# Output projection: column chunks 1 and 2 as one 2 x 2 x 2 block product with seven half-size multiplications

**Profile.** How to read it: one execution, slowest core, us unless ns; L and a number is a source line. 1 busy time by engine, 2 the same in 40 slices (tenths; PEclk the granted TensorE clock), 3 DMA queues, 4 the chain that set the end, 5 groups by cost and what they waited for, 6 DMA issues and landing times.

```text
span 896.1 us, 16341 instructions
## 1 busy us (share of the span) xinstructions
PE 889.6 (99%) x6218; PEld 837.2 (93%) x6218; DVE 639.2 (71%) x984; ACT 422.4 (47%) x658; POOL 260.6 (29%) x464
## 2 busy tenths in 40 slices
PE   9999999999999999999999999999999999999997
PEld 8888999999999999999999999999999988888886
DVE  5686777877787778687868786869686877425465
ACT  4444455545554555555455555455545553113211
POOL 1201515052515251534234333423342310000033
PEclk9999999999999999999999999999999999999999
DMA  8822667775768586858685777586757843542333
GB/s 307 304 93 93 125 197 155 223 158 161 160 220 172 154 167 212 179 143 179 207 181 140 185 205 183 130 192 167 173 134 194 295 156 123 197 162 99 136 124 111
DMA packets 51852, 154.57 MB, mean 172 GB/s; under 512 B 9312, under 2 KB 11360, under 8 KB 51568
## 3 DMA queue, kind: packets, MB, share of 16 engines
q0 software_dynamic: 22112, 62.45, 34.0%
q1 hardware_dynamic: 25296, 82.59, 26.2%
q10 hardware_dynamic: 4416, 9.18, 2.8%
HBM read 137.37 MB, written 13.15 MB: 168 GB/s over the span
## 4 chain that ended last, share of the span: by engine, by line
PE 96%; DVE 2%; DMA 0%; ACT 0%; issue 0%; SPq 0%; DVEq 0%; ACTq 0%
PE proj L1445 76%; PE att L1445 20%; DMA w_raw<-w_in_tiles_dram 0%; DVE w_split L980 0%; DVE w_split L964 0%; DVE scratch L1117 0%; DVE big L1437 0%; DVE scratch L1152 0%; ACT scratch L746 0%; DVE scratch L1100 0%; DVE x_extra L1268 0%; DVE last_stats L1423 0%; DVE operands L1095 0%; DVE proj L1051 0%; DVE scratch L1137 0%
## 5 line engine op out<-in xcount | busy, mean ns | idle before, releaser
L653 ACT ACTIVATE w_split<-w_raw 128x1024 fp32r<-128x1024 f32 x196 | 207.5, 1059 | 229.7 <-PE proj L1445 216.2
L964 DVE TENSOR_TENSOR w_split<-w_raw,w_split 128x1024 fp32r<-128x1024 f32 x196 | 238.5, 1220 | 106.2 <-ACT w_split L653 105.2
L1445 PE MATMUL proj<-w_split,xg_split 128*128 128x256 f32 (+1 forms) x1792 | 281.6, 303 | 0.0
L1445 PEld LDWEIGHTS proj<-w_split,xg_split 128*128 128x128 f32 x1792 | 254.8, 191 | 13.0
L1445 PE MATMUL proj<-xg_split,w_split 128*128 128x256 f32 (+1 forms) x1648 | 253.1, 296 | 0.4 <-DVE w_split L1289 0.4
L1445 PEld LDWEIGHTS proj<-xg_split,w_split 128*128 128x128 f32 x1648 | 230.0, 192 | 8.2 <-issue 0.6
L563 POOL DMA_DIRECT2D scratch<-scratch x240 | 119.7, 600 | 37.3 <-DVE scratch L1152 34.4
L1445 PE MATMUL proj<-sums_low,w_split 128*128 128x256 f32 x448 | 126.8, 283 | 0.0
L1445 PE MATMUL proj<-w_split,sums_low 128*128 128x256 f32 x448 | 126.7, 283 | 0.0
L586 POOL DMA_DIRECT2D w_raw<-w_in_tiles_dram x84 | 74.0, 886 | 140.9 <-DVE w_split L964 112.2
L1445 PE MATMUL att<-w_split,xg_split 128*128 128x512 f32 x432 | 99.9, 389 | 0.0
(11 more groups left out here) (154 smaller groups left out, 767.7 us busy)
## 6 DMA issues: line engine op xcount, KB each, us to landing
w_raw<-w_in_tiles_dram SPq DMA_DIRECT2D x98, 512.0 KB, 4.3
w_raw<-w_in_tiles_dram POOLq DMA_DIRECT2D x84, 512.0 KB, 5.4
w_raw<-w_out_tiles_dram SPq DMA_DIRECT2D x32, 512.0 KB, 3.3
bias_by_distance<-bias_lines POOLq DMA_DIRECT2D x8, 640.0 KB, 6.1
scratch<-scratch POOLq DMA_DIRECT2D x128, 40.0 KB, 2.7
bias<-bias_by_distance POOLq DMA_DIRECT2D x8, 512.0 KB, 4.1
x_res<-in_x_dram ACTq DMA_DIRECT2D x4, 1024.0 KB, 6.2
big<-x_cols_dram SPq DMA_DIRECT2D x7, 512.0 KB, 9.0
```

The costliest lines, as they stand in the source:

```text
L653: nc.scalar.activation(split_view(a, 0), pair_raw(a), ACT.Copy).then_inc(w_hi, 1)
L964: nc.vector.tensor_tensor(split_view(a, 1), pair_raw(a), split_view(a, 0).bitcast(F32), ALU.subtract).then_inc(w_ready, 1)
L1445: return nc.tensor.matmul(dst, lhsT, rhs, start=start, stop=stop, skip_group_check=True)
```

**Timings so far.**

| | before |
|---|---|
| time, median of 3 (lowest to highest) | 898.2 us (898.13 to 898.57) |
| profiled execution: its own time / its span | 898.09 us / 896.1 us |
| busy: PE / PEld / DVE / ACT / POOL | 889.6 / 837.2 / 639.2 / 422.4 / 260.6 us |
| share of the chain that ended last: PE | 96% |
| 780 to 800 us of the span, busy: PE / DVE / ACT / POOL | 20.00 / 6.19 / 3.99 / 0.00 us |
| granted TensorE clock there | 1.00 |

**Task.**

```python
def diff_attention(u, w_in, w_out, ...):
    proj = u @ w_in
    ...
    o = rms_norm(o, subln_g) * (1.0 - lam_init)
    o = merge_blocks(o)
    return (o * jax.nn.silu(z)) @ w_out
...
h = layer_norm(DN_ALPHA * h + diff_attention(h, w_in_0, w_out_0, ...), ln_g_0, ln_b_0)
```

**Change tried.** Chunks 1 and 2 are taken together: rows, k-tiles and columns are each halved, so that the product of 2 x 2 blocks with 2 x 2 blocks is made of seven products (`step` 0 to 6). Each product has four units (`j`), and a unit works on half the rows: 2 x 2 x 3 = 12 matmuls of 512 columns. So the order is chunk 0 (units 0 to 6 and 11), the products (7 to 10 and 12 to 35), then chunk 3 (36 to 43).

- The sums of weight blocks arise in the raw buffers: GpSimd's queue adds one tile to another that was split before (`accum_op=ALU.add`). A second set of four raw buffers lies in `scratch`.
- Four sums of blocks of `g`, for each half of the k-tiles, are made by VectorE in place and split like `g`.
- Products that go into several blocks of the result are copied out of PSUM and added by ScalarE, VectorE and GpSimd; chunks 1 and 2 get their residuals from that (`residual_from`). The rows of chunk 0 stay in `x_res` until ScalarE moves them.
- The last pair's gated heads are turned as those of the other pairs, by one VectorE transpose and sixteen small transfers of GpSimd's queue, in place of sixteen VectorE transposes.
- LayerNorm's gain and offset are loaded after the products' last split, not after chunk 1's loads.

The core of the diff:

```diff
+        def product_unit(step, j):
+            return RING + 3 + j if step == 0 else 2 * RING + RING * step + j
...
+            load_second(2, 2, RING + 2)
+            sp.wait_ge(g_ready, 2 * PAIRS)
+            load_second(3, 2, RING + 3)
+            for j in range(RING):
+                sp.wait_ge(w_ready, ready_count(product_unit(4, j)))
+                load_second(j, 1, RING + j)
+            for m in range(RING):
+                load_out(LATE + m, product_unit(5, m), CHUNKS - 1, m)
+            for m in range(RING, OQ):
+                load_out(LATE + m, LATE + m - RING, CHUNKS - 1, m)
+            sp.wait_ge(w_ready, ready_count(product_unit(6, RING - 1)))
+            sp.dma_start(ln_g_all, ln_g.unsqueeze(0).to_broadcast([P, D])).then_inc(ln_loaded, 16)
+            sp.dma_start(ln_b_all, ln_b.unsqueeze(0).to_broadcast([P, D])).then_inc(ln_loaded, 16)
...
+            def add_out(step, dst, done, c, i):
+                for j in range(RING):
+                    pool.wait_ge(w_ready, ready_count(product_unit(step, j)))
+                    tile = c * OQ + i + j
+                    pool.dma_start(dst(j), w_out_tiles[tile * P:(tile + 1) * P, :], accum_op=ALU.add
+                                   ).then_inc(done(j), 16)
...
+            add_out(0, lane_buffer, lane_added, 2, 0)
+            add_out(1, out_raw_second.__getitem__, second_added.__getitem__, 2, 0)
+            add_out(2, lane_buffer, lane_added, 2, RING)
+            add_out(3, lane_buffer, lane_added, 1, RING)
+            kept_fifth_out, kept_sum_out = kept_products[:, 0], kept_products[:, 1]
+            pool.wait_ge(out_fifth_kept, 1)
+            pool.wait_ge(out_sum_kept, 1)
+            nc.gpsimd.tensor_tensor(bias[:], bias[:], kept_fifth_out, ALU.add).then_inc(out_first_more, 1)
+            pool.wait_ge(out_first_more, 1)
+            nc.gpsimd.tensor_tensor(kept_fifth_out, kept_fifth_out, kept_sum_out, ALU.subtract).then_inc(out_fifth_less, 1)
+            pool.wait_ge(res_scaled, 1)
+            pool.wait_ge(out_fifth_less, 1)
+            nc.gpsimd.tensor_tensor(x_res[:, 0:2], x_res[:, 0:2], kept_fifth_out, ALU.add).then_inc(res_added, 1)
+            nc.gpsimd.tensor_tensor(x_res[:, 2:4], x_res[:, 2:4], kept_sum_out, ALU.subtract).then_inc(res_added, 1)
+            pool.wait_ge(out_first_less, 1)
+            pool.wait_ge(res_scaled, 2)
...
+            def split_out(u):
+                wait_out_raw(act, u)
+                if u < LATE:
+                    act.wait_ge(quarter_done, TOTAL + u - LEAD)
+                elif u < LATE + RING:
+                    act.wait_ge(quarter_done, TOTAL + product_unit(5, 0))
+                else:
+                    act.wait_ge(quarter_done, TOTAL + u - LEAD - RING)
+                nc.scalar.activation(out_split_view(u, 0), out_raw_view(u), ACT.Copy).then_inc(w_hi, 1)
...
+            def g_sum_hi_of(q, i):
+                act.wait_ge(g_summed, G_SUMS.index((q, i)) + 1)
+                if i == 0:
+                    act.wait_ge(scores_done, PAIRS * ST)
+                elif i == 1:
+                    act.wait_ge(g_sum_ready, 4)
+                elif i == 2:
+                    act.wait_ge(quarter_done, TOTAL + product_unit(2, 0))
+                nc.scalar.activation(g_sum(q, i, 0), g_sum_raw(q, i), ACT.Copy).then_inc(g_sum_hi, 1)
+            def keep_first_out():
+                act.wait_ge(quarter_done, TOTAL + PLAIN_LAST)
+                act.wait_ge(w_ready, ready_count(PLAIN_LAST))
+                nc.scalar.activation(bias[:], out_region(0), ACT.Copy).then_inc(out_first_kept, 1)
+            def keep_fifth_out():
+                act.wait_ge(quarter_done, TOTAL + product_unit(3, 0))
+                nc.scalar.activation(kept_products[:, 0], out_region(2), ACT.Copy).then_inc(out_fifth_kept, 1)
+            def move_first():
+                act.wait_ge(quarter_done, TOTAL + product_unit(4, 0))
+                act.wait_ge(stats_ready, ST)
+                nc.scalar.activation(r_rows[:, :, 0:NC], x_res[:], ACT.Copy).then_inc(first_moved, 1)
+                act.wait_ge(first_moved, 1)
...
+                    g_split_hi(G_STEPS[u])
+                for t in SPLITS_AT[u]:
+                    split_out(t)
+                if u < PRODUCTS[0]:
+                    last_late_steps(u)
+                if u == 5:
+                    load_res(act, 0)
+                if u in G_STEPS and u >= PRODUCTS[0]:
+                    last_g_copy()
+                    g_split_hi(G_STEPS[u])
+                for q, i in G_SUM_SPLITS_AT.get(u, ()):
+                    g_sum_hi_of(q, i)
+                if u == PLAIN_LAST:
+                    keep_first_out()
+                if u == product_unit(3, 0):
+                    keep_fifth_out()
+                if u == product_unit(4, 0):
+                    move_first()
+                if u == product_unit(4, 2):
+                    act.wait_ge(res_loaded, 32)
+                    nc.scalar.activation(x_res[:], x_res[:], ACT.Copy, scale=ALPHA).then_inc(res_scaled, 1)
+                if u == product_unit(5, 2):
+                    act.wait_ge(res_added, 2)
+                    load_res(act, 1)
+                if u == product_unit(6, 1):
+                    act.wait_ge(other_loaded, 16)
+                    nc.scalar.activation(res_other, res_other, ACT.Copy, scale=ALPHA).then_inc(res_scaled, 1)
+                if u == product_unit(6, 3):
+                    act.wait_ge(r_ready, 2 * ST)
+                    load_res(act, CHUNKS - 1)
+            act.wait_ge(res_added, 3)
+            act.dma_start(x_last, x[0, (ST - 1) * P:ST * P, (CHUNKS - 1) * NC:D]).then_inc(last_x_loaded, 16)
+            act.wait_ge(last_x_loaded, 16)
...
+            def g_sum_of(q, i):
+                a12, a21 = g_sum_raw(q, 3), g_sum_raw(q, 2)
+                a11, a22 = g_sum_raw(q, 1), g_sum_raw(q, 0)
+                if i == 0:
+                    dve.wait_ge(g_split, SK * (q + 1))
+                    nc.vector.tensor_tensor(a22, a21, a22, ALU.subtract).then_inc(g_summed, 1)
+                elif i == 2:
+                    nc.vector.tensor_tensor(a21, a21, a11, ALU.subtract).then_inc(g_summed, 1)
+                elif i == 1:
+                    dve.wait_ge(g_summed, G_SUMS.index((q, 0)) + 1)
+                    nc.vector.tensor_tensor(a11, a22, a11, ALU.subtract).then_inc(g_summed, 1)
+                else:
+                    dve.wait_ge(g_summed, G_SUMS.index((q, 1)) + 1)
+                    nc.vector.tensor_tensor(a12, a12, a11, ALU.add).then_inc(g_summed, 1)
+            def g_sum_lo_of(q, i):
+                dve.wait_ge(g_sum_hi, G_SUM_SPLITS.index((q, i)) + 1)
+                if i == 0:
+                    dve.wait_ge(av_done, PAIRS * ST)
+                nc.vector.tensor_tensor(g_sum(q, i, 1), g_sum_raw(q, i), g_sum(q, i, 0).bitcast(F32),
+                                        ALU.subtract).then_inc(g_sum_ready, 1)
             def residual(c, s):
...
+            def out_sum():
+                dve.wait_ge(out_first_kept, 1)
+                dve.wait_ge(quarter_done, TOTAL + product_unit(4, 0))
+                nc.vector.tensor_tensor(kept_products[:, 1], out_region(3), bias[:], ALU.add).then_inc(out_sum_kept, 1)
+            def out_less():
+                dve.wait_ge(out_first_more, 1)
+                dve.wait_ge(quarter_done, TOTAL + product_unit(5, 0))
+                nc.vector.tensor_tensor(bias[:], bias[:], out_region(4), ALU.subtract).then_inc(out_first_less, 1)
+            def residual_from(c, s):
+                if c == 2:
+                    dve.wait_ge(quarter_done, TOTAL + product_unit(5, 0))
+                    dve.wait_ge(res_added, s // 2 + 1)
+                    dve.wait_ge(first_moved, 1)
+                    res, bank, n = x_res[:, s], out_region(1 if s < 2 else 4)[:, s % 2], ST + s + 1
+                else:
+                    dve.wait_ge(quarter_done, TOTAL + LATE)
+                    dve.wait_ge(*((res_scaled, 2) if s < 2 else (res_added, 3)))
+                    res, bank, n = res_other[:, s], out_region(0 if s < 2 else 5)[:, s % 2], 2 * ST + s + 1
+                dst = r_rows[:, s, c * NC:(c + 1) * NC]
+                nc.vector.tensor_tensor(dst, res, bank, ALU.add).then_inc(r_ready, 1)
+                dve.wait_ge(r_ready, n)
+                nc.vector.bn_stats(stats[:, s, c], dst).then_inc(stats_ready, 1)
+            for u in range(LATE + 1):
+                if u in G_STEPS and u < PRODUCTS[0]:
+                    g_split_lo(G_STEPS[u])
+                for t in SPLITS_AT[u]:
+                    split_out(t)
+                if u < PRODUCTS[0]:
+                    last_late_steps(u)
+                if u in G_STEPS and u >= PRODUCTS[0]:
+                    g_split_lo(G_STEPS[u])
+                for q, i in G_SUMS_AT.get(u, ()):
+                    g_sum_of(q, i)
+                for q, i in G_SUM_SPLITS_AT.get(u, ()):
+                    g_sum_lo_of(q, i)
```

(215 more changed lines are left out.)

160 lines of the change are left out of this document (64 added, 96 removed).

**Effect.** Faster: a run takes 0.67% less time than it did.

| | before | after |
|---|---|---|
| median (lowest to highest) | 898.2 us (898.13 to 898.57) | 892.44 us (891.34 to 892.75) |
| ratio, 95% interval | | 0.9933 (0.9916 to 0.9950) |
| profiled execution: its time / its span | 898.09 / 896.1 us | 891.34 / 889.5 us |
| busy DVE / ACT / POOL | 639.2 / 422.4 / 260.6 us | 673.1 / 448.0 / 298.6 us |

The kernel is faster by 5.8 us, not by 9.9 us, and 892.44 lies just above the range; the profiled execution, at 891.34, lies inside it. TensorE's granted clock is 1.00.

A forecast was written before the change was run, and what follows sets the result against it. The prediction took TensorE to set the time: 898.2 us before, less 10.9 us of matmuls, plus 1 us of waits, gives 888.3 us, between 886.8 and 892.0 us.

The forecast's parts named there:

- the size of the saving: Chunks 1 and 2: seven block products need 336 matmuls in place of 384, taking 10.9 us off TensorE.
- units 8 to 15: Tightest stretch: VectorE needs 26 us, TensorE 24.5 us; a lag of 2 to 3 us stays hidden.
- I allow 1 us of waits there and in all: Steps 5 and 6: GpSimd's additions hold back VectorE's residuals, with splits in order behind them; 1 us for all waits.
- The wait that it named: Steps 5 and 6: VectorE's residuals wait for GpSimd's additions, within the 1 us allowed for all waits.
- a lead of 8 us: Units 8 to 15: weight splits run three units, 8 us, ahead of TensorE.

**Why the prediction was right on the saving and wrong on the waits.**

**Main cause.** The seven products do take 10.88 us of matmuls off TensorE. In the profiled execution 4.13 us of that come back as waits in the last product, because float32 additions on GpSimd and VectorE's weight splits hold each other up for whole instructions. GpSimd's third and fourth addition stretched a pair of splits to 5.95 us, where a pair takes 2.36 us alone, and the fifth stretched the split of that product's last unit to 2.10 us from 1.21. The first two additions stretched a pair as much, but cost no time: VectorE would have waited there for ScalarE anyway. With GpSimd's additions cut to 8 of 512 columns (most of these sums left out) and everything else kept, the second pair was ready 3.1 us earlier after the start of step 5 and the last split 4.0 us earlier, the waits were gone, and the kernel took 888.01 us in place of 892.44.

**Right: the size of the saving.** The forecast was 48 matmuls of 512 columns at 0.227 us, 10.9 us. Steps 1 to 5 each last 10.88 us without a gap, and with the waits removed the kernel took 888.0 us, 10.3 us under the kernel before (898.36 us on that chip). In that run's profile the matmuls behind the attention insert, ahead of the products, start 0.97 us later than in the kernel before; why is open.

**Right: units 8 to 15.** The forecast held that VectorE may fall 2 to 3 us behind there unseen. VectorE did fall behind: a split whose high part ScalarE had finished at 775.56 us was begun at 778.52, 3.0 us later. Even so TensorE has no gap from the first product to the end of step 5, although accumulating transfers landed in 8.1 us and not in the 5.4 us of the input projection.

**Wrong: "I allow 1 us of waits there and in all".** This term for steps 5 and 6 was mis-sized: it is 4.13 us in the profiled execution. The forecast saw GpSimd's additions as something that VectorE's residuals wait for, and gave them no price on VectorE itself. The wait that it named did not occur (no residual had to wait for an addition), and the price that it left out did. With the additions moved onto VectorE, 1.22 us each, the kernel took 889.56 us, 2.9 us less than with them on GpSimd: the third and fourth took 2.27 us of VectorE there, and from GpSimd they had held it for 3.59 us. The Trainium skill, SBUF — State Buffer, section Who interferes with whom, says that a VectorE instruction with two inputs in SBUF contends with a GpSimd instruction that reads SBUF, that the shared port pair is an exclusive lock, and that issue order decides which of the two blocks. The trace agrees: 1.22 us became 2.59 and 3.43 us, 2.40 us on GpSimd became 3.26 and 3.41.

**Wrong: a lead of 8 us.** The lead is the time from the end of a split to its use. The forecast took three units for it, 8.16 us, but a split starts only when its buffer is free and passes through two engines. In a calm stretch unit 27's split ended at 804.03 us and TensorE came to it at 809.60 us: 5.6 us of lead. The schedule for steps 5 and 6 had two splits (of chunk 3 too), a residual and statistics for each half-size unit, 3.58 us of VectorE against 2.72 us of TensorE, which the forecast did not add up. Without the holds this just fits (with the small additions the last product took 10.98 us in place of 10.88), so the holds had no room.

**Shares.** The causes eat one lead, so each cure gives back most of the loss, and their gains do not add. With the four residuals put behind the splits, holds and all, the kernel took 888.03 us. With ScalarE's wait for a load of x taken out of the way of two splits it took 889.99 us, and one gap of 1.79 us was left, behind a split held by the fifth addition, with a fall of TensorE's clock after it that cost another 1.7 us. That change also moved two additions to where they held VectorE for 0.8 us in place of 3.6, so what the wait alone costs is not shown. Neither that wait nor VectorE's crowded slots cost more than 0.1 us once GpSimd's additions were small, though both were still in the trace.

**Open.** The 0.4 us wait in the attention insert of chunk 0 (0.2 to 0.6 us in the experiments) was not pursued, nor why three of the four executions were 0.8 to 1.4 us slower than the profiled one. The 4.13 us account for the profiled execution, at 891.34 us; the rest up to the median of 892.44 us was in no trace.

**What to carry to other kernels.**

Price an operation that is moved to GpSimd on VectorE too: where it meets VectorE instructions with both inputs in SBUF, allow for up to its whole time on VectorE (additions of 2.40 us lengthened splits by 0.8 to 2.2 us here), and compare that with the time VectorE would need itself. It costs nothing where VectorE would have waited anyway. Work out the lead of a pipeline from a trace, from the end of the preparation to its use, and add up the engine's work for the slots in which several streams meet. In such slots put what TensorE waits for first, and residuals or statistics, which have room, behind it.

**What the runs showed of the hardware.**

- Operations with at most one input in SBUF are not held: with ScalarE's scaling two slots later, a residual on VectorE took 0.69 us and its statistics 0.69 us while an addition on GpSimd ran (817.59 to 820.01 us; the residual's other input is in PSUM); the split behind them, with both inputs in SBUF, took 2.04 us. The Trainium skill, SBUF — State Buffer, section Who interferes with whom, says that a VectorE instruction with at most one SBUF input, outside the two-port modes, does not contend.
- In that kernel TensorE waited 1.79 us before unit 35, and then its clock fell. The stretches of one microsecond (span, busy us and counts of PE, PEld, DVE, ACT, POOL, then granted clock, DMA share, GB/s):

```profile
833.00:834.00 1.00, 0.89 (x3) 0.77 (x4) 1.00 (x2) 0.83 (x1) 0.00 (x0) 0.82 0.08 8
834.00:835.00 1.00, 1.00 (x4) 0.71 (x4) 1.00 (x2) 0.00 (x0) 0.00 (x0) 0.50 0.54 147
...
838.00:839.00 1.00, 1.00 (x6) 0.80 (x5) 0.00 (x0) 0.00 (x0) 0.00 (x0) 1.00 0.97 397
```

  The clock is at the lower of its two levels, 1.2 GHz, for about 3 us, and the unit's twelve matmuls take 837.56 - 833.12 = 4.44 us in place of 2.72. The wait cost 3.5 us, nearly twice its length. The changed kernel's waits of up to 1.46 us left the clock at 1.00.
